# Convolution taps copied inside SBUF instead of through a DRAM scratch, and another order of residual loads behind the last mixer tile

## Chip, cores and metric

One Trainium2 chip, all 8 cores. Each core runs the same program on one batch element (4096 tokens of width 1024). The metric is device time in microseconds of the slowest core.

## What is computed

```
h = layer_norm(x) * (1 + sc1) + sh1
a_val, a_gate, u_pool, gate_a, gate_b = split(h @ w_in)      # 512, 512, 512, 1024, 1024 columns
ya = a_val * sigmoid(a_gate)
ya = causal_dwconv(ya, w_dw_a, b_dw_a)                       # depthwise, 31 taps, 512 channels
ya = silu(layer_norm(ya)) @ w_pw_a
yb = (causal_multiscale_pool(u_pool) @ w_pool per group) * pool_scale
mix = (sigmoid(gate_a) * ya + sigmoid(gate_b) * yb) @ w_out
x = layer_norm(ALPHA * x + g1 * mix)                         # x1 below
h = layer_norm(x) * (1 + sc2) + sh2
v, gt = split(causal_dwconv(h @ w_up, w_dw_f, b_dw_f))       # 3 taps
x = layer_norm(ALPHA * x + g2 * ((gelu(gt) * v) @ w_down))
```

The change touches the line with the 31 taps, and the loads that the sum `ALPHA * x + g1 * mix` of the last tile needs.

## The kernel before

**Two phases over 8 tiles of 512 tokens.** The mixer phase goes over all tiles first (to about 714 us of the profiled execution), then the channel phase (the gated MLP, "FFN" here) goes over all tiles again. Each engine has its program written out by hand, in order, and waits on semaphores; nothing is reordered. `Sig.at(it, k)` is the count that the k-th signal of tile `it` brings.

**A mixer tile on TensorE (PE):** four pairs of products with w_in for the gated channels (`proj`, L584, 16 matmuls a pair), four for the pooling branch, two gates, then `conv` (L597) for four chunks of 128 channels, then transposes and the output product of the tile before (`mix_out`, L665), gates and branches. Tile 0 has filler products instead (`idle_products`, L561) ahead of `conv`.

**How the convolution gets its operand.** VectorE (DVE) writes the gated rows of chunk c into `glu` (`gate_glu`, L1102), channels on partitions, even and odd tokens apart. `conv` wants them as `taps`: 16 channels times two token phases on 32 partitions, four copies of that at partition offsets 0, 32, 64 and 96, copy j shifted by j tokens, with a history of 12 further columns on the left. For that the chunk makes a round trip: ScalarE's queue stores it to a DRAM scratch `glu_d` (`store_glu`, L874, one transfer of 128 KB), and after its landing SyncE's queue (SP) loads it four times (`load_taps`, L327, four transfers of 134 KB, each 256 rows of 536 bytes). That is 16 loads a tile. The history of a tile comes from the columns that earlier tiles left in the scratch; a block of zeros stands ahead of the first.

**What stands on SP around it.** Ahead of the taps of tile t stand the four stores of finished x1 row blocks of tile t - 2 (`store_x1`, L334) and the row loads for tile t + 1 (`load_front`, L287); behind them SP waits for the last tap and issues `load_res` (L316). SP's transfers all go into one queue.

**Behind the last mixer tile.** PE goes on with FFN pairs 0 and 1, then `mix_out(last, s)` for s = 0 to 3, then FFN pairs 2, 3, 4, 5. Those take the PSUM banks that `mix_out(last, 0)` to `(last, 3)` filled; they are free once DVE has run `mix_res(last, s)` (L1070), which needs the residual rows in `xr[s]`. The rows come by `load_res(last, s)`, which must wait until the buffer's former content, x1 of the tile before, is stored (`store_x1(last - 1, s)`) and its statistics are taken (`mix_stats(last - 1, s)` on DVE). For s = 3 these statistics stand on DVE behind the second FFN pair. `load_up(n)` (L343) fetches FFN weights for pair n over the same SP queue.

Of the kernel before, what the change touches and what calls it, by code (L numbers as in the profile page):

```python
# [7 lines left out]
BF16 = mybir.dt.bfloat16  # L8
# [53 lines left out]
def build_nc(nt=NT):  # L62
# [23 lines left out]
    h2_d = dmid("h2", [S, D], BF16)  # L86
    glu_d = dmid("glu", [8 * P, PAD + S // 2], BF16)
    grow_d = dmid("grow", [1, D], F32)
# [55 lines left out]

    o_gs, o_r, o_y = take(4096), take(17280), take(8192)
    glu = at("glu", o_gs, [P, 4, 2, HB], BF16)
    zT = at("zT", o_gs, [P, 4, T], BF16)
# [31 lines left out]
    identf = at("identf", o_s, [P, NTAB])  # L179
    zeros = at("zeros", o_w, [P, 8, PAD], BF16)  # L180
    g1b = at("g1b", o_ln1, [P, D])
# [8 lines left out]
    def sig(name, per):  # L190
        return Sig(nc, es, name, per)
# [9 lines left out]
    q_x2 = [sig("q_x2_%d" % i, 16) for i in range(2)]  # L201
    q_zero = sig("q_zero", 16)
    q_glu = [sig("q_glu%d" % c, 16) for c in range(4)]
    q_tap = [sig("q_tap%d" % c, 64) for c in range(4)]
    q_x1 = [sig("q_x1_%d" % s, 16) for s in range(NSUB)]
# [23 lines left out]
    v_glu, v_var, v_z, v_pool, v_gate = sig("v_glu", 4), sig("v_var", 1), sig("v_z", 8), sig("v_pool", 4), sig("v_gate", 16)  # L229
    v_sum = sig("v_sum", 8)  # L230
    v_res, v_ln1, v_ap, v_ln2, v_ln0 = sig("v_res", 8), sig("v_ln1", 12), sig("v_ap", 8), sig("v_ln2", 12), sig("v_ln0", 12)
# [46 lines left out]
    def sync_program(e):  # L278
# [39 lines left out]
        def load_taps(it, c):  # L318
            if it == 0 and c == 0:
                e.wait_ge(q_zero.sem, 16)  # L320
                e.wait_ge(*t_mod.at(3, 0))
            if it > 0:
                e.wait_ge(*t_conv.at(it - 1, c))
            e.wait_ge(q_glu[c].sem, 16 * (it + 1))
            for j in range(4):
                x0 = it * HB + PAD - 12 - j
                e.dma_start(out=taps[32 * j:32 * j + 32, 8 * c:8 * c + 8, :],  # L327
                            in_=glu_d[2 * c * P:(2 * c + 2) * P, x0:x0 + 268].rearrange("(g p) t -> p g t", g=8)).then_inc(
                    q_tap[c].sem, 16)

# [18 lines left out]
        for s in range(NSUB):  # L349
            load_front(0, s)  # L350
        e.wait_ge(*p_set.at(0, 1))
        e.dma_start(out=glu_d[:, 0:PAD].rearrange("(c p) t -> p c t", p=P), in_=zeros[:, :, :]).then_inc(q_zero.sem, 16)

        for it in range(nt):
            if it == 1:
                for s in range(2, 4):
                    load_third(s)
            for c in range(4):
                load_taps(it, c)
                if it == 1 and c > 0:  # L360
# [12 lines left out]
            if it == 1:
                load_out_weight(7)
            if it > 0:
                for s in range(NSUB):
                    if s == 0:
                        e.wait_ge(q_tap[3].sem, 64 * (it + 1))
                    load_res(it - 1, s)
            if it == 1:  # L380
                e.wait_ge(*v_fold.at(0, 7))
                for i in range(2):
                    e.dma_start(out=ln1[:, i, :], in_=lnv_d[i:i + 1, :].broadcast_to([P, D])).then_inc(q_ln1.sem, 16)
            if 0 < it < last:
# [15 lines left out]
        load_res(last, 0)  # L400
        load_up(14)
        store_x1(last - 1, 2)
        load_res(last, 1)
        load_up(15)
        load_up(16)
        load_up(17)
        store_x1(last - 1, 3)
        load_res(last, 2)
        load_res(last, 3)

# [103 lines left out]
    def tensor_program(e):  # L514
# [75 lines left out]
        def conv(it, c, b):  # L590
            e.wait_ge(*free[b])
            e.wait_ge(q_tap[c].sem, 64 * (it + 1))
# [196 lines left out]
    def scalar_program(e):  # L789
# [63 lines left out]
        def conv_out(it, c):  # L853
# [8 lines left out]
            if it == 0:  # L862
                here = yb[:, 2 * c:2 * c + 2, :].rearrange("p h b -> p (h b)")
                if c == 0:
                    for k in range(4):
                        e.wait_ge(q_glu[k].sem, 16)
                if c > 1:
                    e.wait_ge(*v_sum.at(0, 2 * c - 3))
                e.activation(out=squared(0, c), in_=here, func=AF.Square)._wait_ge(
                    *a_conv.at(0, 2 * c + 1)).then_inc(a_sq.sem, 1)  # L870

        def store_glu(it, c):
            e.wait_ge(*v_glu.at(it, c))
            e.dma_start(out=glu_d[2 * c * P:(2 * c + 2) * P, PAD + it * HB:PAD + (it + 1) * HB].rearrange(  # L874
                "(p w) t -> p w t", w=2), in_=glu[:, c, :, :]).then_inc(
                q_glu[c].sem, 16)

# [29 lines left out]
        for it in range(nt):  # L907
            for c in range(4):
                if it > 0 and c in (0, 2):
                    e.wait_ge(*p_merge.at(it - 1, 5 if c == 0 else 6))  # L910
                e.activation(out=sc[:, sig_slot[c], :], in_=ps[:, glu_pair[c][1], :], func=AF.Sigmoid)._wait_ge(
                    *t_a1.at(it, 2 * c + 1)).then_inc(a_sig.sem, 1)
                if c > 0:
                    store_glu(it, c - 1)
# [4 lines left out]
            pool_in(it, 0)  # L919
            store_glu(it, 3)  # L920
            for g in range(1, 4):
                pool_in(it, g)
# [100 lines left out]
    def vector_program(e):  # L1023
# [75 lines left out]
        def gate_glu(it, c):  # L1099
            b = glu_pair[c][0]  # L1100
            e.wait_ge(*a_sig.at(it, c))
            e.tensor_tensor(out=glu[:, c, :, :], in0=by_phase(ps[:, b, :]), in1=by_phase(sc[:, sig_slot[c], :]),  # L1102
                            op=ALU.mult)._wait_ge(*t_a1.at(it, 2 * c)).then_inc(v_glu.sem, 1)
# [230 lines left out]
    def gpsimd_program(e):  # L1334
# [35 lines left out]
        def squares(it):  # L1370

            for c in range(4):
                here = yb[:, 2 * c:2 * c + 2, :].rearrange("p h b -> p (h b)")
                if c == 0:
                    for k in range(4):
                        e.wait_ge(q_glu[k].sem, 16 * (it + 1))
# [3 lines left out]
        e.memset(zeros[:, :, :], 0.0).then_inc(p_set.sem, 1)  # L1380
        e.memset(eps_t[:, :], EPS).then_inc(p_set.sem, 1)
# [7 lines left out]
        e.wait_ge(q_cols.sem, 16)  # L1389
        e.wait_ge(q_zero.sem, 16)  # L1390
        for it in range(nt):
# [3 lines left out]
            for g in range(4):  # L1395
# [130 lines left out]
def _prep_shared(w_ada, b_ada, w_in, w_dw_a, b_dw_a, ln_a_g, ln_a_b, w_pw_a, w_pool, pool_scale, w_out,  # L1526
# [79 lines left out]
```

## Time and profile before

| | us |
|---|---|
| three timed runs: lowest, median, highest | 1649.15, 1816.39, 1847.86 |
| the profiled execution | 1654.23 |
| its span, first to last instruction of the slowest core (core 6) | 1652.7 |
| spans of its eight cores | 1630.0 to 1652.7 |
| PE busy in the span | 1580.4 |

All times of the trace below are of core 6 and count from the start of its span. PE is TensorE's matmuls, SPq and ACTq are the DMA-issuing instructions of SyncE and ScalarE. A row of a timeline or of the chain begins with its start and its length in us.

### The profile page before, as it was taken

Reading aid. Unit: us, or ns where it says so; the run is one execution under the profiler, and the core shown is the slowest. Engines: PE = TensorE matmul, PEld = TensorE weight load, DVE = VectorE, ACT = ScalarE, POOL = GpSimd, SP = SyncE. Lnnn points to the kernel's source line nnn. Section 1 sums busy time; section 2 is a strip of 40 time slices with the busy share of each in tenths; the row PEclk is TensorE's granted clock in tenths of the full one; section 3 lists DMA queues with packets and bytes.
Section 4 is the critical chain, followed back from the end, with each engine's and each line's share of the span. In section 5 each row is a group of like instructions: output and inputs, shape, how many; then the busy total and the mean of one; then the engine's idle time right before and its main releaser. Section 6 shows DMA issues by size and latency. Waiting matters only on the chain.

```text
span 1652.7 us, 24987 instructions; the slowest of 8 cores (1630.0 to 1652.7 us)
## 1 busy us (share of the span) xinstructions
PE 1580.4 (96%) x8698; PEld 741.3 (45%) x8698; DVE 1235.6 (75%) x1775; ACT 864.1 (52%) x1655; POOL 572.9 (35%) x772
## 2 busy tenths in 40 slices
PE   2899999999999999989999999999999999999997
PEld 1444444454444445434444444444444444444443
DVE  2154787877778685869779698697696896985986
ACT  2365628273736464627538447366275374473550
POOL 1142443434343434426405224135043052241350
PEclk9899999999999999999999999999999999999999
DMA  9997676767576756997622112222222221122101
GB/s 173 160 191 198 155 165 126 183 132 173 125 180 128 169 129 168 221 180 186 204 90 90 51 64 90 64 70 84 69 79 70 90 89 41 75 90 64 65 1 64
DMA packets 128812, 196.04 MB, mean 119 GB/s; under 512 B 40112, under 2 KB 81328, under 8 KB 127152
## 3 DMA queue, kind: packets, MB, share of 16 engines
q1 hardware_dynamic: 107152, 151.71, 31.8%
q0 software_dynamic: 12832, 38.54, 15.2%
q10 hardware_dynamic: 8704, 4.20, 0.9%
q8 instruction: 71, 1.16, 0.3%
q14 instruction: 53, 0.43, 0.1%
HBM read 180.47 MB, written 56.14 MB: 143 GB/s over the span
## 4 chain that ended last, share of the span: by engine, by line
PE 77%; DMA 10%; DVE 5%; SPq 3%; ACT 2%; issue 2%; POOL 1%; DVEq 0%; ACTq 0%; POOLq 0%
PE ps L757 36%; PE ps L771 18%; PE ps L584 14%; PE ps L665 5%; DMA sb_win<-win 3%; SPq L327 3%; PE ps L642 2%; DMA glu<-sb_glu 2%; DMA sb_taps<-glu 2%; DVE sb_xr L1060 1%; DMA sb_xr<-x 1%; DMA x<-sb_xr 1%; DVE sb_xr L1058 1%; DVE sb_sc L1112 1%; DVE sb_sc L1109 1%
## 5 line engine op out<-in xcount | busy, mean ns | idle before, releaser
L757 PE MATMUL ps<-sb_hT,sb_wup 128*128 128x512 bf16 x2816 | 612.2, 380 | 7.9 <-DVE sb_xr L1070 7.9
L757 PEld LDWEIGHTS ps<-sb_hT,sb_wup 128*128 128x128 bf16 x2816 | 275.7, 98 | 342.9 <-DVE sb_xr L1070 8.7
L584 PE MATMUL ps<-sb_hT,sb_win 128*128 128x512 bf16 x1792 | 400.2, 381 | 3.8 <-DMA sb_win<-win 2.2
L771 PE MATMUL ps<-sb_wdn,sb_gT 128*128 128x512 bf16 x1408 | 305.4, 379 | 1.6 <-DVE sb_sc L1282 1.3
L584 PEld LDWEIGHTS ps<-sb_hT,sb_win 128*128 128x128 bf16 x1792 | 174.0, 98 | 217.4 <-issue 8.5
L1473 POOL TENSOR_TENSOR sb_gT<-sb_yg,sb_sc 128x512 bf16<-128x512 f32 x176 | 224.1, 1275 | 55.5 <-ACT sb_yg L985 55.5
L771 PEld LDWEIGHTS ps<-sb_wdn,sb_gT 128*128 128x128 bf16 x1408 | 137.7, 98 | 168.1 <-DVE sb_sc L1282 1.8
L1462 POOL TENSOR_TENSOR sb_mg<-sb_sc 128x512 bf16<-128x512 f32 x64 | 104.7, 1637 | 261.5 <-DVE sb_sc L1112 261.4
L999 ACT ACTIVATE sb_yg<-ps,sb_cols 128x512 f32<-128x512 f32 x176 | 137.8, 783 | 63.8 <-PE ps L757 63.6
L999 ACT ACTIVATE sb_sc<-ps,sb_cols 128x512 f32<-128x512 f32 x176 | 136.1, 773 | 41.8 <-PE ps L757 30.0
L1279 DVE SCALAR_TENSOR_TENSOR sb_sc<-ps,sb_cols,sb_sc 128x511 f32<-128x511 f32 x176 | 130.9, 744 | 23.0 <-ACT sb_stash L1002 22.0
L985 ACT ACTIVATE sb_yg<-sb_yg 128x512 f32<-128x512 f32 x176 | 111.1, 631 | 70.0 <-POOL sb_yg L1482 42.3
L1482 POOL TENSOR_TENSOR sb_sc<-sb_sc,sb_carry 128x2 f32<-128x2 f32 x154 | 30.0, 195 | 331.1 <-DVE sb_sc L1282 329.2
L1279 DVE SCALAR_TENSOR_TENSOR sb_yg<-ps,sb_cols,sb_yg 128x511 f32<-128x511 f32 x176 | 131.0, 744 | 9.1 <-ACT sb_stash L1002 7.1
L1282 DVE SCALAR_TENSOR_TENSOR sb_yg<-ps,sb_cols,sb_yg 128x510 f32<-128x510 f32 x176 | 131.8, 749 | 6.2
L1282 DVE SCALAR_TENSOR_TENSOR sb_sc<-ps,sb_cols,sb_sc 128x510 f32<-128x510 f32 x176 | 131.8, 749 | 6.2
L1035 DVE BATCH_NORM_STATS2 sb_st<-sb_xr 128x6 f32<-128x512 f32 x184 | 116.4, 675 | 2.3 <-DMA sb_xr<-x 1.9
L665 PE MATMUL ps<-sb_wout,sb_mg 128*128 128x512 bf16 x512 | 113.1, 379 | 0.6 <-POOL sb_mg L1462 0.6
L893 ACT ACTIVATE sb_sc<-ps 128x512 f32<-128x512 f32 x128 | 68.9, 598 | 74.7 <-POOL sb_mg L1462 66.8
L793 ACT ACTIVATE sb_lnt<-sb_mv,sb_eps_t 128x1 f32<-128x1 f32 (+1 forms) x40 | 11.8, 295 | 179.0 <-DVE sb_mv L1318 178.8
L1482 POOL TENSOR_TENSOR sb_yg<-sb_yg,sb_carry 128x2 f32<-128x2 f32 x154 | 30.0, 195 | 206.3 <-DVE sb_yg L1282 206.3
L1058 DVE SCALAR_TENSOR_TENSOR sb_xs<-sb_xs,sb_mv,sb_ln2g 128x1024 f32<-128x1024 f32 x31 | 39.8, 1284 | 69.2 <-ACT sb_rs L794 69.2
(123 smaller groups left out, 1618.8 us busy)
## 6 DMA issues: line engine op xcount, KB each, us to landing
sb_xr<-x SPq DMA_DIRECT2D x64, 512.0 KB, 5.9
sb_xs<-x SPq DMA_DIRECT2D x60, 512.0 KB, 4.2
sb_taps<-glu SPq DMA_DIRECT2D x128, 134.0 KB, 5.8
x<-sb_xr SPq DMA_DIRECT2D x32, 512.0 KB, 3.5
out<-sb_xs SPq DMA_DIRECT2D x31, 512.0 KB, 2.6
wsc<-wff POOLq DMA_DIRECT2D x21, 512.0 KB, 6.4
sb_win<-win POOLq DMA_DIRECT2D x14, 512.0 KB, 34.6
sb_wup<-wsc SPq DMA_DIRECT2D x14, 512.0 KB, 13.8
```

Source lines behind the costliest of these rows:

```text
L584: mm = e.matmul(ps[:, b, :], lhsT=win[:, k, kc, :], rhs=hT[it % 2][:, kc, :], start=(kc == 0), stop=(kc == KC - 1))
L665: mm = e.matmul(ps[:, b, :], lhsT=mg[:, kc, s * P:(s + 1) * P], rhs=wout[:, kc, h * 512:(h + 1) * 512], start=(kc == 0), stop=(kc == KC - 1))
L757: mm = e.matmul(ps[:, b, :], lhsT=wup[n][:, w, kc, :], rhs=hT[0][:, kc, :], start=(kc == 0), stop=(kc == KC - 1))
L771: mm = e.matmul(ps[:, b, :], lhsT=gT[:, n, s * P:(s + 1) * P], rhs=wdn[:, n, h * 512:(h + 1) * 512], start=(n == 0), stop=(n == NFF - 1))
L893: e.activation(out=sc[:, 2 * (j % 3) + w, :], in_=ps[:, pair[w], :], func=AF.Sigmoid)._wait_ge(*t_g.at(it, 2 * j + w)).then_inc(a_gate.sem, 1)
L985: e.activation(out=yg[n % NY], in_=yg[n % NY], func=AF.Gelu_apprx_tanh).then_inc(a_gelu.sem, 1)
L999: e.activation(out=(yv, yg)[w][n % NY], in_=ps[:, b, :], func=AF.Identity, scale=u_col(C_WDWF, 2, ch), bias=cols[:, C_BDWF + ch:C_BDWF + c ...
L1035: e.bn_stats(out=st[:, s, a, :], in_=rows[:, a * 512:(a + 1) * 512]).then_inc(sg.sem, 1)
L1279: e.scalar_tensor_tensor(out=y[:, 1:T], in0=ps[:, b, 0:T - 1], scalar=u_col(C_WDWF, 1, ch), in1=y[:, 1:T], op0=ALU.mult, op1=ALU.add)._wai ...
L1282: e.scalar_tensor_tensor(out=y[:, 2:T], in0=ps[:, b, 0:T - 2], scalar=u_col(C_WDWF, 0, ch), in1=y[:, 2:T], op0=ALU.mult, op1=ALU.add)._wai ...
L1462: e.tensor_tensor(out=mg[:, j, :], in0=sc[:, q, :], in1=sc[:, q + 1, :], op=ALU.add)._wait_ge(*v_gate.at(it, 2 * j + 1)).then_inc(p_merge. ...
L1473: e.tensor_tensor(out=gT[:, n, :], in0=yg[n % NY], in1=yv[n % NY], op=ALU.mult)._wait_ge(*a_gelu.at(it, n)).then_inc(p_g.sem, 1)
```

## The change

The store and the scratch are gone. `load_taps` copies from `glu` in SBUF to `taps` in SBUF: for each of the four shifts one transfer per token phase, so eight a chunk and 32 a tile, each 128 rows of 536 bytes into 16 partitions (every second one of a block of 32). For the rows to come out in the order that `taps` wants, the columns of w_in that make the gated channels are dealt anew on the host. The history is now kept in SBUF: `hist` takes the last 16 columns of `glu` at the end of a tile, and is copied ahead of `glu` at the start of the next (two small copies a tile on DVE). What waited for a store's landing now waits for taps or for `hist`. Behind the last mixer tile SP's order is another one, and on DVE `mix_stats(last - 1, 3)` moves from behind FFN pair 1 to behind pair 0.

```diff
         def load_taps(it, c):
             if it == 0 and c == 0:
-                e.wait_ge(q_zero.sem, 16)
                 e.wait_ge(*t_mod.at(3, 0))
             if it > 0:
                 e.wait_ge(*t_conv.at(it - 1, c))
-            e.wait_ge(q_glu[c].sem, 16 * (it + 1))
+            if c == 0:
+                e.wait_ge(*v_hist.at(it, 0))
+            e.wait_ge(*v_glu.at(it, c))
             for j in range(4):
-                x0 = it * HB + PAD - 12 - j
-                e.dma_start(out=taps[32 * j:32 * j + 32, 8 * c:8 * c + 8, :],
-                            in_=glu_d[2 * c * P:(2 * c + 2) * P, x0:x0 + 268].rearrange("(g p) t -> p g t", g=8)).then_inc(
-                    q_tap[c].sem, 16)
+                for w in range(2):
+                    e.dma_start(out=taps[32 * j + w:32 * j + 32:2, 8 * c:8 * c + 8, :],
+                                in_=glu[:, c, w, 4 - j:272 - j]).then_inc(q_tap[c].sem, 16)
...
         load_up(13)
         store_x1(last - 1, 1)
         load_res(last, 0)
-        load_up(14)
         store_x1(last - 1, 2)
         load_res(last, 1)
+        store_x1(last - 1, 3)
+        load_res(last, 2)
+        load_up(14)
+        load_res(last, 3)
         load_up(15)
         load_up(16)
         load_up(17)
-        store_x1(last - 1, 3)
-        load_res(last, 2)
-        load_res(last, 3)
...
-        def store_glu(it, c):
-            e.wait_ge(*v_glu.at(it, c))
-            e.dma_start(out=glu_d[2 * c * P:(2 * c + 2) * P, PAD + it * HB:PAD + (it + 1) * HB].rearrange(
-                "(p w) t -> p w t", w=2), in_=glu[:, c, :, :]).then_inc(
-                q_glu[c].sem, 16)
...
+            if it == 0:
+                e.wait_ge(*p_set.at(0, 0))
+            else:
+                e.wait_ge(*v_hist.at(it - 1, 1))
+            e.tensor_copy(out=glu[:, :, :, 0:PAD], in_=hist[:, :, :, :])._wait_ge(*t_a1.at(it, 0)).then_inc(v_hist.sem, 1)
             gate_glu(it, 0)
...
             gate_glu(it, 3)
+            if it < last:
+                e.wait_ge(*v_hist.at(it, 0))
+                e.tensor_copy(out=hist[:, :, :, :], in_=glu[:, :, :, HB:HB + PAD])._wait_ge(*v_glu.at(it, 3)).then_inc(
+                    v_hist.sem, 1)
...
+                if it == 0 and n == 0:
+                    mix_stats(last - 1, 3)
                 if it == 0 and n == 1:
-                    mix_stats(last - 1, 3)
                     for s in range(NSUB):
                         mix_res(last, s)
                         mix_norm(last, s)
...
-    win = np.ascontiguousarray(np.concatenate([chunk_cols(w_in[0], n) for n in order], axis=1))
+    by_group = np.arange(P).reshape(8, 16).T.ravel()
+    w_mix = w_in[0].copy()
+    w_mix[:, :8 * P] = w_in[0][:, :8 * P].reshape(D, 8, P)[:, :, by_group].reshape(D, 8 * P)
+    win = np.ascontiguousarray(np.concatenate([chunk_cols(w_mix, n) for n in order], axis=1))
```

On SP, behind the last mixer tile, this stands before the change from the last but two row stores on (`x` is x1 in DRAM; `sb_xr_90` to `_93` are the buffers `xr[0]` to `xr[3]`; `sb_wup_80` to `_83` the weights of FFN pairs 14 to 17):

```order
L334 DMA x<-sb_xr_91 128x1024
L316 DMA sb_xr_90<-x 128x1024
L343 DMA sb_wup_80<-wsc 128x2x1024
L334 DMA x<-sb_xr_92 128x1024
L316 DMA sb_xr_91<-x 128x1024
L343 DMA sb_wup_81<-wsc 128x2x1024
L343 DMA sb_wup_82<-wsc 128x2x1024
L343 DMA sb_wup_83<-wsc 128x2x1024
L334 DMA x<-sb_xr_93 128x1024
L316 DMA sb_xr_92<-x 128x1024
L316 DMA sb_xr_93<-x 128x1024
```

The store of `xr[3]` stands behind the weights of pairs 15 to 17. On the same engine, in the same place, this stands after it:

```order
L331 DMA x<-sb_xr_91 128x1024
L313 DMA sb_xr_90<-x 128x1024
L331 DMA x<-sb_xr_92 128x1024
L313 DMA sb_xr_91<-x 128x1024
L331 DMA x<-sb_xr_93 128x1024
L313 DMA sb_xr_92<-x 128x1024
L340 DMA sb_wup_80<-wsc 128x2x1024
L313 DMA sb_xr_93<-x 128x1024
L340 DMA sb_wup_81<-wsc 128x2x1024
L340 DMA sb_wup_82<-wsc 128x2x1024
L340 DMA sb_wup_83<-wsc 128x2x1024
```

All stores and residual loads now stand ahead of the weights of pairs 15 to 17, and only pair 14's stand between the last two loads.

In an ordinary mixer tile, on SP, before the change (the last two row loads of the tile, the taps, the first residual load):

```order
L287 DMA sb_xr_92<-x 128x1024
L287 DMA sb_xr_93<-x 128x1024
L327 DMA sb_taps<-glu 32x8x268 x16
L316 DMA sb_xr_90<-x 128x1024
```

and after it:

```order
L284 DMA sb_xr_92<-x 128x1024
L284 DMA sb_xr_93<-x 128x1024
L325 DMA sb_taps<-sb_glu 16x8x268 x32
L313 DMA sb_xr_90<-x 128x1024
```

The place is the same; 16 issues have become 32, with half the rows in each.

## Rows read from the trace of the kernel before

**Rows 1.** The page's first part, PE's share: busy us, share, instructions.

```profile
PE 1580.4 (96%) x8698; PEld 741.3 (45%) x8698; DVE 1235.6 (75%) x1775; ACT 864.1 (52%) x1655; POOL 572.9 (35%) x772
```

**Rows 2.** What PE waited for, whole span: us in total, times, longest.

```profile
PE ps L597 <- DMA sb_taps<-glu: 13.6, 10, 3.4
PE ps L757 <- DVE sb_xr L1070: 7.9, 1, 7.9
```

**Rows 3.** The same list for 35 to 110 us, then 110 to 200 us.

```profile
PE ps L597 <- DMA sb_taps<-glu: 4.7, 4, 1.7
...
PE ps L597 <- DMA sb_taps<-glu: 3.4, 1, 3.4
```

**Rows 4.** SP's timeline in tile 6: start, length of the run of issues, count.

```profile
555.14 3.00 SPq L287 DMA_DIRECT2D sb_xr<-x  x2
560.95 9.28 SPq L327 DMA_DIRECT2D sb_taps<-glu  x16
```

**Rows 5.** DVE's and PE's timelines of that tile; in brackets the wait before.

```profile
559.37 0.64 DVE L1102 TENSOR_TENSOR sb_glu<-ps,sb_sc 128x512 bf16<-128x512 f32 x1
...
577.38 1.06 PE L597 MATMUL ps<-sb_taps,sb_wt 128*32 128x256 bf16 x32 [1.60 <-DMA sb_taps<-glu]
```

**Rows 6.** Line L327, 550 to 590 us: duration ns min/median/max, then issue to landing.

```profile
L327 SPq DMA_DIRECT2D sb_taps<-glu x16: 325/452/908, 560.9 to 569.6; - x16
...
DMA to landing us min/median/max: 4.0/5.9/7.6
```

**Rows 7.** SP's issues of 128 rows each: L334 whole span, L316 in tile 6.

```profile
L334 SPq DMA_DIRECT2D x<-sb_xr x32: 319/326/332, 207.4 to 789.6; - x32
...
L316 SPq DMA_DIRECT2D sb_xr<-x x4: 352/374/383, 577.4 to 578.8; - x4
```

**Rows 8.** DMA packets, 568 to 573 us (taps alone are moving).

```profile
DMA packets 1954, 0.99 MB, mean 197 GB/s; under 512 B 115, under 2 KB 1954, under 8 KB 1954
```

**Rows 9.** Stretches: start:end, length, PE busy (matmuls), granted clock, DMA share, GB/s.

```profile
66.19:81.04 14.85, 10.12 (x145) 0.77 0.82 144
166.40:177.03 10.63, 7.18 (x162) 0.84 0.93 244
332.78:338.40 5.62, 5.59 (x162) 1.00 0.39 62
...
745.00:750.00 5.00, 5.00 (x13) 0.51 0.90 148
568.00:573.00 5.00, 5.00 (x28) 1.00 1.22 197
579.00:583.00 4.00, 4.00 (x38) 1.00 1.00 405
```

**Rows 10.** The chain that ended last: start, length, what.

```profile
56.08 10.47 DMA glu<-sb_glu
...
715.47 16.59 DMA x<-sb_xr
...
732.12 11.93 DMA sb_xr<-x
...
744.89 20.13 PE ps L757 x81
...
960.28 75.97 PE ps L757 x352
```

**Rows 11.** SP's and DVE's timelines behind the last mixer tile.

```profile
711.39 2.14 SPq L343 DMA_DIRECT2D sb_wup<-wsc  x3
716.46 15.99 SPq L316 DMA_DIRECT2D sb_xr<-x  x2
...
722.40 1.25 DVE L1070 SCALAR_TENSOR_TENSOR sb_xr<-sb_xr,ps 128x512 f32<-128x512 f32 x2
...
744.14 1.28 DVE L1070 SCALAR_TENSOR_TENSOR sb_xr<-sb_xr,ps 128x512 f32<-128x512 f32 x2 [8.60 <-DMA sb_xr<-x]
```

**Rows 12.** Span and mean granted clock of another core.

```profile
core 3: 1642.1 us, clock 0.994
```

More of the change, by code:

```diff
@@ L86, in build_nc @@
     h2_d = dmid("h2", [S, D], BF16)
-    glu_d = dmid("glu", [8 * P, PAD + S // 2], BF16)
     grow_d = dmid("grow", [1, D], F32)
@@ L143, in build_nc @@
     hT = [at("hT0", o_h0, [P, KC, T], BF16), at("hT1", o_h1, [P, KC, T], BF16)]
-    o_gs, o_r, o_y = take(4096), take(17280), take(8192)
-    glu = at("glu", o_gs, [P, 4, 2, HB], BF16)
+    o_gs, o_r, o_y = take(4352), take(17280), take(8192)
+    glu = at("glu", o_gs, [P, 4, 2, PAD + HB], BF16)
+    hist = sb("hist", [P, 4, 2, PAD], BF16)
     zT = at("zT", o_gs, [P, 4, T], BF16)
@@ L179, in build_nc @@
     identf = at("identf", o_s, [P, NTAB])
-    zeros = at("zeros", o_w, [P, 8, PAD], BF16)
     g1b = at("g1b", o_ln1, [P, D])
@@ L201, in build_nc @@
     q_x2 = [sig("q_x2_%d" % i, 16) for i in range(2)]
-    q_zero = sig("q_zero", 16)
-    q_glu = [sig("q_glu%d" % c, 16) for c in range(4)]
-    q_tap = [sig("q_tap%d" % c, 64) for c in range(4)]
+    q_tap = [sig("q_tap%d" % c, 128) for c in range(4)]
     q_x1 = [sig("q_x1_%d" % s, 16) for s in range(NSUB)]
@@ L229, in build_nc @@
     v_glu, v_var, v_z, v_pool, v_gate = sig("v_glu", 4), sig("v_var", 1), sig("v_z", 8), sig("v_pool", 4), sig("v_gate", 16)
-    v_sum = sig("v_sum", 8)
+    v_sum, v_hist = sig("v_sum", 8), sig("v_hist", 2)
     v_res, v_ln1, v_ap, v_ln2, v_ln0 = sig("v_res", 8), sig("v_ln1", 12), sig("v_ap", 8), sig("v_ln2", 12), sig("v_ln0", 12)
@@ L350, in sync_program @@
             load_front(0, s)
-        e.wait_ge(*p_set.at(0, 1))
-        e.dma_start(out=glu_d[:, 0:PAD].rearrange("(c p) t -> p c t", p=P), in_=zeros[:, :, :]).then_inc(q_zero.sem, 16)
         for it in range(nt):
@@ L377, in sync_program @@
                     if s == 0:
-                        e.wait_ge(q_tap[3].sem, 64 * (it + 1))
+                        e.wait_ge(q_tap[3].sem, 128 * (it + 1))
                     load_res(it - 1, s)
@@ L591, in conv @@
             e.wait_ge(*free[b])
-            e.wait_ge(q_tap[c].sem, 64 * (it + 1))
+            e.wait_ge(q_tap[c].sem, 128 * (it + 1))
             for h in range(2):
@@ L864, in conv_out @@
                 if c == 0:
+                    e.wait_ge(*v_hist.at(0, 1))
                     for k in range(4):
-                        e.wait_ge(q_glu[k].sem, 16)
+                        e.wait_ge(q_tap[k].sem, 128)
                 if c > 1:
@@ L912, in scalar_program @@
                     *t_a1.at(it, 2 * c + 1)).then_inc(a_sig.sem, 1)
-                if c > 0:
-                    store_glu(it, c - 1)
                 if it == 1 and c == 0:
@@ L918, in scalar_program @@
                     normalise(2, c - 1)
-            pool_in(it, 0)
-            store_glu(it, 3)
-            for g in range(1, 4):
+            for g in range(4):
                 pool_in(it, g)
@@ L1101, in gate_glu @@
             e.wait_ge(*a_sig.at(it, c))
-            e.tensor_tensor(out=glu[:, c, :, :], in0=by_phase(ps[:, b, :]), in1=by_phase(sc[:, sig_slot[c], :]),
+            e.tensor_tensor(out=glu[:, c, :, PAD:PAD + HB], in0=by_phase(ps[:, b, :]), in1=by_phase(sc[:, sig_slot[c], :]),
                             op=ALU.mult)._wait_ge(*t_a1.at(it, 2 * c)).then_inc(v_glu.sem, 1)
@@ L1373, in squares @@
                 here = yb[:, 2 * c:2 * c + 2, :].rearrange("p h b -> p (h b)")
-                if c == 0:
-                    for k in range(4):
-                        e.wait_ge(q_glu[k].sem, 16 * (it + 1))
+                if c < 2:
+                    if it < last:
+                        e.wait_ge(*v_hist.at(it, 1))
+                    e.wait_ge(q_tap[2 * c].sem, 128 * (it + 1))
+                    e.wait_ge(q_tap[2 * c + 1].sem, 128 * (it + 1))
                 e.tensor_tensor(out=squared(it, c), in0=here, in1=here, op=ALU.mult)._wait_ge(
                     *a_conv.at(it, 2 * c + 1)).then_inc(p_sq.sem, 1)
-        e.memset(zeros[:, :, :], 0.0).then_inc(p_set.sem, 1)
+        e.memset(hist[:, :, :, :], 0.0).then_inc(p_set.sem, 1)
         e.memset(eps_t[:, :], EPS).then_inc(p_set.sem, 1)
@@ L1389, in gpsimd_program @@
         e.wait_ge(q_cols.sem, 16)
-        e.wait_ge(q_zero.sem, 16)
         for it in range(nt):
@@ L1412, in gpsimd_program @@
                     for c in range(4):
-                        e.wait_ge(q_tap[c].sem, 64)
+                        e.wait_ge(q_tap[c].sem, 128)
                     load_in(8)
```

## The prediction, made blind

> **What bounds the kernel now.** I read the page first: PE is busy for 1580.4 us of a span of 1652.7 [rows 1], so whatever the other engines do, only the 72 us in which PE stands still can be given back, the start of the kernel among them. Then the list of what PE waited for [rows 2]: the taps of the convolution (13.6 us in ten waits) and one wait of 7.9 us in the channel phase, on DVE's `mix_res`. Those two are the places that the change touches. Cut by stretches [rows 3], 4.7 us of the taps' waits fall in tile 0, 3.4 in tile 1, so 5.5 in the six tiles after.
>
> An ordinary tile (tile 6) shows why the taps are late [rows 4, 5]. SP is through with the row loads at 558.1, and then stands until 560.95, since the first chunk's store must land before its taps may be loaded. The 16 issues take 9.3 us. The fourth chunk's `conv` was ready to run at 575.8 and ran at 577.4. Two more limits lie close behind. From issue to landing a tap load took 4.0 to 7.6 us [rows 6]. And the queue is full: with taps alone moving, 1954 packets less the 115 small ones landed in 5 us [rows 8], 368 rows a microsecond, which makes 11.1 us for the 16 x 256 = 4096 rows of a tile. It is not bytes that fill it: at a share of 1.22 the engines moved 197 GB/s, while residual rows of 4096 bytes went at 405 [rows 9].
>
> A wait costs PE more than its length. In tile 1 the convolution and the transposes behind it took 10.63 us at a mean granted clock of 0.84, and the same 162 matmuls in tile 3, with no wait, 5.62 at 1.00 [rows 9]: 5.0 us for a wait of 3.4. Behind the wait of 7.9 us PE ran at 0.51, the lower of its two levels [rows 9]: 81 matmuls took 20.13 us, where 352 in a row take 75.97 (0.216 each, so 17.5 for 81) [rows 10]: 2.6 us more.
>
> **The change part by part: the taps.** Removed: 32 stores and the landing that SP waited for. Added: 16 more issues a tile on SP. Rows to copy: as many as before, 32 x 128 = 4096. The trace shows no copy from SBUF to SBUF and no issue of this shape, so both are bounded.
>
> Issue: transfers of 128 rows took 0.33 us (row stores) and 0.37 (residual loads) [rows 7]; the taps of before, 256 rows each, 0.45 in the middle, 0.33 at least [rows 6]. With 0.04 between two, 32 issues take 11.8 us at 0.33 and 15.7 at 0.45. SP starts at 558.1 instead of 560.95, as the fourth gated chunk is there by 560.0 [rows 5] and the others before it. The last issue then ends at 570.0 or at 573.8; before it was 570.2. So the wait that goes is nearly eaten by the doubled issue: at 0.33 nothing is lost, at 0.45 SP becomes the limit.
>
> Drain: the queue of 4096 rows, started 2.8 us earlier and without the store's 1024 pieces in between, is through by about 558.1 + 11.1 = 569.2, and a little more for the way from issue to first packet, if a row costs what it costs now. So the last landing comes 4.0 to 5.9 us behind the last issue, as in an emptier queue [rows 6]: 574.0 to 575.9 at the short issue, 577.8 to 579.7 at the long one. Needed: 575.8. I take the short issue, since the new transfers have the row count of rows 7 and not of rows 6. For tiles 2 to 7 that gives back 5.0 of 5.5 us; the other end is a loss of up to 2.3 us in each of six tiles, 14.
>
> The taps of one transfer land in 32 neighbouring partitions, and they move at half the rate of a load that lands in 128 [rows 9]. The Trainium skill (SBUF — State Buffer, "Door 1: The DMA port swizzle") says that partitions 0 to 31 reach only eight of SBUF's sixteen DMA ports; the trace agrees, with 197 GB/s against 405. By that rule the 16 partitions of the new transfers, every second one of the same block, still have those eight ports, the 11.1 us stay, and a source in SBUF saves no drain; by a rule of bytes alone the drain would be 5.4 us (2.2 MB at 405), and the sum the same, since SP's issue is then last.
>
> Tile 0: the second chunk's store took 10.47 us to land [rows 10], as weight loads filled the queue, so SP could start late. The copies can be issued that much earlier, but share the queue with those loads until about 66; most of their 11.1 us of rows is still to go then, as before, less what slipped through and less the stores' own share. I take 3.0 of it; the ends are 0 and 7.0 (4.7 of waits, and 10.12 us of PE at a clock of 0.77, of which 2.3 are the clock's) [rows 3, 9]. Tile 1: SP has row loads and weights between the chunks, so its last issue comes no earlier; the queue is shorter. I take 3.5 of the 5.0; ends 0 and 5.0.
>
> DVE gets two copies of 128 elements a tile. They stand ahead of `gate_glu(it, 0)` and behind `gate_glu(it, 3)`; what hides them is that SP is busy with row loads until 558.1 while the chunks are gated from some 4 us before 560.0 on. A few tenths there cost nothing; without that cover they would delay the first tap by as much. POOL's and ScalarE's squares now wait for taps, which `conv`, their source, needs anyway. ScalarE loses 32 issues and is not late anywhere near.
>
> **The order behind the last mixer tile.** Before, the store of `xr[3]` was issued at 715.47 behind three weight loads [rows 11] and took 16.59 us to land, the load behind it 11.93 [rows 10]; DVE's last `mix_res` ran at 744.14 after 8.6 us of waiting [rows 11], and PE with it. Now the store has no weights of pairs 15 to 17 ahead of it. 512 KB move in 1.3 us at 405 GB/s [rows 9], so the store is through some 3 to 4 us behind its issue, by about 719. The load may go once DVE has also taken its statistics, now behind FFN pair 0, that is 2.9 us (pair 1) ahead of 722.40 [rows 11]: 719.5. With pair 14's 512 KB ahead it lands by about 725, or 732 if it takes the 11.93 of before. DVE's four `mix_res` with their statistics come every 2.8 us from 722.40 on [rows 11], the last at 730.8, or at 732. PE needs it 7.9 us before 744.89, at 737.0 [rows 2, 10]. There are 4 us of room, so the wait and its clock go: 10.5, of which I take 10. The statistics moved ahead of pair 1 on DVE delay that pair by 1.4 us, to 722.4 at its end; `mix_out(last, 3)` writes its banks behind three such products and is likely later; what cover lacks there would cost up to 1.4. What is late next: the weights of pairs 14 to 17, now behind the rows; PE comes to pair 14 twelve pairs of 3.45 us (16 x 0.216) behind pair 2, some 40 us later.
>
> **The sum.** 3.0 + 3.5 + 5.0 + 10 = 21.5 us, so 1654.2 becomes 1632.7. The cores agree: core 3 ended 10.6 us earlier than core 6 [rows 12], having no wait of 7.9, and gains by the taps alone. The profiled execution lies 5 us above the lowest of the three timed runs, and far from their median of 1816, which belongs to disturbed executions; the forecast is for an undisturbed one: **1630**.
>
> **Rivals.** (a) SP becomes the limit: 32 issues at 0.45 us. Against it rows 7, for it that a copy reshapes 128 partitions into 16 x 8. Tiles 2 to 7 then lose 4 to 14 us instead of gaining 5, tile 1 gains nothing: 1654.2 - 13 + 8 = 1649. The Trainium skill (DMA: Bandwidth & Descriptors, "Rules for kernel authors") says to coalesce small transfers into large ones; the change does the opposite, halving 134 KB. No row here shows transfers of half the size.
> (b) The residual rows stay late: the last load took 11.93 us for 512 KB with no weights issued ahead of it for 18 us [rows 10, 11], so these transfers may be slow in themselves, as where all cores store and load at once. Then the 10 us stay: 1643.
> (c) Slower than before: the copy itself is slow, reads and writes of 16 DMA engines meeting on the same ports of SBUF. A row costs an engine 16 / 368 = 43 ns now. From about 59 ns the last tap lands more than 1.3 us late in each of eight tiles and the 10 us are gone; at 85, double, the rows take 22.3 us, 8.5 late a tile: 1654.2 + 68 - 10 = 1712. Against it: the write side stays as it is, and the source rows are spread over all 128 partitions.
> (d) All goes, tile 0's clock too: 7.0 + 5.0 + 5.5 + 10.5 = 28, 1626, or 1621 beside the lowest run.
>
> **How the numbers follow.** Forecast 0.60 (1620 to 1642), (a) 0.14, (b) 0.12, (c) 0.06, (d) 0.08. A range of 1613 to 1654 leaves out (c), the bad end of (a) and the best of (d), under 0.2. About 2% is what a measurement of this kernel tells from no change; 21.5 us are 1.3%. Faster by over 2% (below 1616 to 1621) needs (d) and a little more: 0.07. Slower needs (c) at over 72 ns a row: 0.06. Within 2%: 0.87.
>
> **What would show it.** Issues of taps near 0.33 us each, the last before 571 in a tile like tile 6; no wait of `conv` from tile 2 on, 2 us in tile 0; the last residual load landing before 732 and no wait on `mix_res`. A landing time above 8 us, or issues of 0.45, would make it wrong.

## Result and profile after

The changed kernel takes 1693.11 us in the median of four runs (1692.73 to 1696.0). Here and in all ratios below, executions in which a die ran disturbed are left out, which leaves 1649.15 and 1649.56 for before, and in some of those that stay, pairs of cores still show a mean clock near 0.977 instead of 0.994. The ratio is **1.0268**, 95% interval [1.0252, 1.0285]: slower by 2.7%, where 1630 was forecast with a range up to 1654.

The profiled execution took 1692.73 us; its slowest core is core 4, where that of before was core 6. The page and the list of what PE waited for, against [rows 1, 2]:

```profile
span 1691.2 us, 24954 instructions; the slowest of 8 cores (1678.5 to 1691.2 us)
...
PE 1585.5 (94%) x8554; PEld 751.9 (44%) x8698; DVE 1237.5 (73%) x1790; ACT 866.2 (51%) x1655; POOL 569.4 (34%) x772
```

```profile
PE ps L592 <- DMA sb_taps<-sb_glu: 48.2, 16, 6.0
```

The waits on taps grew from 13.6 to 48.2 us, two in each tile; the wait on `mix_res` is gone. In the chain that ended last, SP's issues of taps grew from 2.6% of the span to 8.7%. Tile 6 shows how, against [rows 4 to 6]. DVE's, SP's and PE's timelines, and the issues of that tile (duration in ns min/median/max):

```profile
593.08 0.65 DVE L1088 TENSOR_TENSOR sb_glu<-ps,sb_sc 128x512 bf16<-128x512 f32 x1
```

```profile
588.71 2.73 SPq L284 DMA_DIRECT2D sb_xr<-x  x2
591.64 21.46 SPq L325 DMA_DIRECT2D sb_taps<-sb_glu  x32
```

```profile
609.57 1.06 PE L592 MATMUL ps<-sb_taps,sb_wt 128*32 128x256 bf16 x32 [1.06 <-DMA sb_taps<-sb_glu]
614.74 1.90 PE L592 MATMUL ps<-sb_taps,sb_wt 128*32 128x256 bf16 x32 [4.12 <-DMA sb_taps<-sb_glu]
616.57 3.59 PE L567 MATMUL ps<-sb_identb,sb_xb 128*128 128x128 bf16 x32
```

```profile
L325 SPq DMA_DIRECT2D sb_taps<-sb_glu x32: 547/598/1114, 591.6 to 612.5; - x32
...
DMA to landing us min/median/max: 2.1/2.1/3.7
```

SP starts before the fourth chunk is gated (593.7), so the store's landing is indeed saved. But it then issues for 21.5 us, 0.67 a transfer, where it took 9.3 for 16 before. The last issue ends 19.4 us behind the gated rows, against 10.2 before, and the matmuls of the last two chunks wait 5.2 us for their taps. A transfer lands 2.1 us after its issue (5.9 before), and the DMA engines are busy for a share of only 0.38. Windows of the taps alone, and of the convolution with its transposes (columns as in [rows 9]):

```profile
600.00:610.00 10.00, 8.94 (x111) 4.91 (x113) 2.18 (x4) 9.44 (x13) 7.58 (x7) 1.00 0.38 99
```

```profile
606.58:620.16 13.58, 8.40 (x161) 7.19 (x162) 5.87 (x7) 10.03 (x19) 7.71 (x8) 0.76 0.55 177
```

The queue that was at a share of 1.22 with 197 GB/s [rows 9] is at 0.38 with 99. The second window is the work that took 5.62 us at full clock in tile 3 of before [rows 9]: 13.58 less 5.62 less 5.18 of waits leaves 2.8 us that the lower clock behind the waits took in this tile (0.76 over the whole window).

At the transition DVE's four `mix_res` now follow one another with waits under 1 us, against 8.60 in [rows 11], and PE goes through without one, at a clock of 1.00 between 770 and 790 us:

```profile
771.90 1.27 DVE L1056 SCALAR_TENSOR_TENSOR sb_xr<-sb_xr,ps 128x512 f32<-128x512 f32 x2
...
782.05 1.28 DVE L1056 SCALAR_TENSOR_TENSOR sb_xr<-sb_xr,ps 128x512 f32<-128x512 f32 x2 [0.68 <-DMA sb_xr<-x]
```

The balance of the spans, 1691.2 - 1652.7 = +38.5: waits on taps +34.6; the transition -10.5 (7.9 of wait, and the 2.6 of clock that the prediction read behind it). The 14.4 that remain are a figure by subtraction. Most of them can be seen: the same matmuls of the convolution and of the transposes, the work right behind the waits, kept PE busy for 54.6 us in all before and for 67.6 after, 13.0 more at the lower clock. Before, then after (busy us, then mean ns of one):

```profile
L597 PE MATMUL ps<-sb_taps,sb_wt 128*32 128x256 bf16 x1024 | 34.2, 288 | 13.8 <-DMA sb_taps<-glu 13.6
L572 PE MATMUL ps<-sb_identb,sb_xb 128*128 128x128 bf16 x288 | 20.4, 237 | 0.7 <-ACT sb_sc L893 0.7
```

```profile
L592 PE MATMUL ps<-sb_taps,sb_wt 128*32 128x256 bf16 x1024 | 39.4, 310 | 48.2 <-DMA sb_taps<-sb_glu 48.2
L567 PE MATMUL ps<-sb_identb,sb_xb 128*128 128x128 bf16 x288 | 28.2, 287 | 0.7 <-ACT sb_sc L883 0.7
```

### The profile page after: what moved, and what is told of

It reads as the page before. It is cut to its first block, busy times and chain, and to the rows that moved or that the text cites. A ratio compares the mean times of both kernels' runs of the same rounds, so it can differ in the third digit from the quotient of the medians.

```text
span 1691.2 us, 24954 instructions; the slowest of 8 cores (1678.5 to 1691.2 us)
## 1 busy us (share of the span) xinstructions
PE 1585.5 (94%) x8554; PEld 751.9 (44%) x8698; DVE 1237.5 (73%) x1790; ACT 866.2 (51%) x1655; POOL 569.4 (34%) x772
## 4 chain that ended last, share of the span: by engine, by line
PE 77%; SPq 9%; DVE 5%; DMA 5%; issue 2%; ACT 1%; POOL 0%; DVEq 0%; POOLq 0%; ACTq 0%
PE ps L752 35%; PE ps L766 18%; PE ps L579 11%; SPq L325 9%; PE ps L660 6%; PE ps L637 3%; DMA sb_ada_b<-wada 2%; DVE sb_xr L1046 1%; PE ps L567 1%; DMA sb_x<-x 1%; DMA sb_taps<-sb_glu 1%; PE ps L592 1%; DVE sb_st L1021 1%; DVE sb_sc L1098 1%; DVE sb_xr L1044 1%
## 5 line engine op out<-in xcount | busy, mean ns | idle before, releaser
L579 PE MATMUL ps<-sb_hT,sb_win 128*128 128x512 bf16 x1752 | 394.7, 380 | 5.0 <-DVE sb_g1b L1174 1.2
```

Of the source, the lines that this page charges most:

```text
L579: mm = e.matmul(ps[:, b, :], lhsT=win[:, k, kc, :], rhs=hT[it % 2][:, kc, :], start=(kc == 0), stop=(kc == KC - 1))
```

## Experiments

Theory 1: SP's time for an issue, about 0.6 us for each of the 32, sets when the taps arrive. Theory 2: the copies inside SBUF are slow themselves. Two questions came on top: what makes an issue cost 0.6, and what the new order is worth by itself.

**The order alone.** The kernel before, with only these lines of the change:

```diff
-        load_up(14)
         store_x1(last - 1, 2)
         load_res(last, 1)
+        store_x1(last - 1, 3)
+        load_res(last, 2)
+        load_up(14)
+        load_res(last, 3)
         load_up(15)
...
+                if it == 0 and n == 0:
+                    mix_stats(last - 1, 3)
```

> The kernel before with SP's new order behind the last mixer tile and the earlier statistics of its last rows, taps as before. Theory (the order is a gain by itself, the taps' issue is the whole loss): TensorE's wait of 7.9 us on mix_res at the start of the second phase goes, with the half-clock stretch behind it; about 10 us less than before, 1639 to 1645, ratio 0.993 to 0.997. Rival (the gain at the transition comes from the lighter DMA queue of the copied taps): the wait stays, same time as before within 3 us, ratio 0.998 to 1.002.

The ratio to before is 0.9944 [0.9912, 0.9976]. The wait on `mix_res` is on no list; taps kept 11.3 us of waits on its slowest core. A second series on another chip:

> The order alone a second time, beside the pairs on one chip: ratio 0.991 to 0.998 again, 1639 to 1645.

It gave 0.9973 [0.9926, 1.002], an interval that reaches past 1. So a gain of about half a per cent, shown by one series of two; the wait on `mix_res` is absent in both.

**Two issuers.** The odd phase's transfers from ScalarE:

```diff
-                for w in range(2):
-                    e.dma_start(out=taps[32 * j + w:32 * j + 32:2, 8 * c:8 * c + 8, :],
-                                in_=glu[:, c, w, 4 - j:272 - j]).then_inc(q_tap[c].sem, 16)
+                e.dma_start(out=taps[32 * j:32 * j + 32:2, 8 * c:8 * c + 8, :],
+                            in_=glu[:, c, 0, 4 - j:272 - j]).then_inc(q_tap[c].sem, 16)
...
+        def odd_taps(it, c):
...
+                    odd_taps(it, c - 1)
...
```

> The changed kernel with the odd time phase's 16 transfers of a tile issued by ScalarE and the even ones' 16 by SyncE. Theory 1 (SyncE's issue at about 0.64 us a transfer is the limit): SyncE needs 16 x 0.64 = 10 us a tile and is done before the taps are wanted; TensorE's waits on taps fall from 48 us to under 10, the clock stays up, and the time is 1630 to 1645, unless ScalarE's 10 us of issues a tile hold up its own work. Theory 2 (the copies themselves are slow: SBUF to SBUF rows of 536 B on the DMA engines): two issuers change nothing, waits of 30 us or more, 1680 to 1695.

With the same copies, bytes and rows the waits on taps fall from 48.2 to 1.4 us, as theory 1 has it and theory 2 forbids. An issue costs about the same on both engines. PE's list, then the two lines' issues:

```profile
PE ps L602 <- DVE sb_sc L1146: 12.5, 6, 2.1
...
PE ps L591 <- DMA sb_taps<-sb_glu: 1.4, 2, 0.8
```

```profile
L324 SPq DMA_DIRECT2D sb_taps<-sb_glu x128: 547/604/3062, 50.0 to 663.0; - x128
...
L876 ACTq DMA_DIRECT2D sb_taps<-sb_glu x128: 553/625/1643, 52.2 to 659.3; - x128
```

The ratio to before is 1.0046 [1.0023, 1.0069], not under 1. ScalarE's issues stand between its activations and hold them up (issues of line L876 are 4% of the chain), and PE waits instead for DVE's sums, 12.5 us in six waits. My 1630 to 1645 missed that; the expectation named the condition without a price. ScalarE's timeline in tile 5:

```profile
490.94 0.60 ACT L882 ACTIVATE sb_ub<-ps 128x512 f32<-128x512 f32 x1 [3.17 <-PE ps L578]
491.07 2.52 ACTq L876 DMA_DIRECT2D sb_taps<-sb_glu  x4
493.63 1.57 ACT L882 ACTIVATE sb_ub<-ps 128x512 f32<-128x512 f32 x3 [2.09 <-issue]
```

**Pairs of chunks.** The taps of two chunks in one transfer, 16 a tile of 256 rows:

```diff
+            if c % 2 == 1:
+                for j in range(4):
+                    for w in range(2):
+                        e.dma_start(out=taps[32 * j + w:32 * j + 32:2, 8 * c - 8:8 * c + 8, :],
+                                    in_=glu[:, c - 1:c + 1, w, 4 - j:272 - j]).then_inc(q_tap[c].sem, 16)
...
```

> The changed kernel with the taps of two chunks in one transfer: 16 transfers of 256 rows a tile, begun after the second and the fourth chunk. Theory 1a (an issue has a large fixed part: 0.6 us for 128 rows, 0.7 to 0.8 for 256): 16 x 0.8 = 13 us instead of 21, but half of it only after the fourth chunk; waits of TensorE fall to 10 to 25 us, 1640 to 1665. Theory 1b (the issue goes by rows, 0.6 per 128, so 1.2 for 256): nothing is gained and the later start costs; 1690 to 1710. Theory 2 (the copies are slow, not the issue): same bytes and rows, later start, 1690 to 1710, but with issues of 0.8 us or less.

Issue of 256 rows, landing, and PE's wait:

```profile
L326 SPq DMA_DIRECT2D sb_taps<-sb_glu x128: 565/626/3742, 52.2 to 660.1; - x128
...
DMA to landing us min/median/max: 3.2/5.1/11.4
```

```profile
PE ps L594 <- DMA sb_taps<-sb_glu: 8.1, 7, 2.3
```

Twice the rows cost 0.03 us more, so the price is nearly all per transfer (I had expected 0.7 to 0.8). The ratio is 1.0012 [0.9974, 1.0049]: with the same bytes and rows in half the transfers, the loss of 2.7% is gone.

**A probe of forms**, one form a chunk:

```diff
+                    if c == 1:
+                        e.dma_start(out=taps[32 * j + 16 * w:32 * j + 16 * w + 16, 8:16, :],
+                                    in_=glu[:, 1, w, 4 - j:272 - j]).then_inc(q_tap[1].sem, 16)
+                    if c == 2:
+                        e.dma_start(out=taps[:, 16 + 2 * j + w, :],
+                                    in_=glu[:, 2, w, 4 - j:272 - j]).then_inc(q_tap[2].sem, 16)
+                    if c == 3:
+                        for r in range(2):
+                            e.dma_start(out=taps[32 * j + w:32 * j + 32:2, 24 + 4 * r:28 + 4 * r, :],
+                                        in_=glu[64 * r:64 * r + 64, 3, w, 4 - j:272 - j]).then_inc(q_tap[3].sem, 16)
...
```

> A look at the issue time by form, one form a chunk; the data of chunks 1 and 2 are dealt otherwise than the convolution wants, so the output is not the reference's. Chunk 0: 128 rows from 128 partitions into 8 rows of every second of 32 partitions, as changed (0.60 us). Chunk 1: the same into 16 partitions in a row; if the stride of two partitions sets the price it falls to 0.35 to 0.45, else 0.60. Chunk 2: 128 rows, one of each partition, into 128 partitions; if the regrouping into few partitions sets the price 0.33 to 0.40, else 0.60. Chunk 3: the changed form cut into halves of 64 rows; if the price goes by rows 0.30 to 0.35, if it is fixed 0.55 to 0.60. Theory 1 wants TensorE's waits to follow the sum of SyncE's issue times (8 x each form, 16 for chunk 3), theory 2 wants them unchanged at 48 us.

Chunks 0 to 3 in order:

```profile
L326 SPq DMA_DIRECT2D sb_taps<-sb_glu x64: 557/598/1093, 47.0 to 717.2; - x64
...
L329 SPq DMA_DIRECT2D sb_taps<-sb_glu x64: 547/598/5303, 52.6 to 723.0; - x64
...
L332 SPq DMA_DIRECT2D sb_taps<-sb_glu x64: 464/601/1869, 62.9 to 728.5; - x64
...
L336 SPq DMA_DIRECT2D sb_taps<-sb_glu x128: 586/594/2401, 68.1 to 739.5; - x128
```

From SBUF to SBUF every form tried costs 0.6 us: neither other target partitions, nor leaving the regrouping out, nor half the rows makes it cheaper. With 40 issues a tile PE waited 85.5 us for taps, and the span was 1727.4 us.

**All four chunks in one transfer**, 8 a tile of 512 rows:

```diff
+            if c == 3:
+                for j in range(4):
+                    for w in range(2):
+                        e.dma_start(out=taps[32 * j + w:32 * j + 32:2, :, :],
+                                    in_=glu[:, :, w, 4 - j:272 - j]).then_inc(q_tap[3].sem, 16)
...
```

> The changed kernel with the taps of all four chunks in one transfer: 8 transfers of 512 rows a tile, all of them after the fourth chunk. Theory 1 (an SBUF to SBUF issue costs SyncE about 0.6 us whatever its rows; 64, 128 and 256 rows measured 0.594, 0.598 and 0.626): 8 x 0.65 = 5 us and some 5 to 7 us of landing, 10 to 12 us after the last gated rows, where TensorE comes for them some 18 us after these; waits on taps under 5 us in all, no slower than the pairs, 1630 to 1645, ratio 0.987 to 0.996. Rival (the later start costs more than the issues give, or a 512-row issue takes 1 us or more): waits of 15 us or more, 1655 or above.

The ratio is 1.0102 [1.0069, 1.0136]: my expectation missed, the rival held. Issue, landing and wait:

```profile
L326 SPq DMA_DIRECT2D sb_taps<-sb_glu x64: 577/924/2802, 59.2 to 663.0; - x64
...
DMA to landing us min/median/max: 3.7/7.7/10.2
```

```profile
PE ps L594 <- DMA sb_taps<-sb_glu: 29.7, 8, 9.4
```

Here the queue is the limit again. In tile 6 SP could begin only with the fourth chunk, at 571.37, and was through with its issues after 7.0 us; PE had its taps at 585.82: 4096 rows in 14.4 us, no quicker than the 11.1 at the rate of [rows 8]. In between the copies moved 190 GB/s at a share of 1.20, as the loads of before did (197 at 1.22):

```profile
573.00:583.00 10.00, 10.00 (x77) 4.93 (x75) 5.58 (x12) 6.34 (x10) 5.74 (x7) 1.00 1.20 190
```

Tiles 0 and 1 alone waited 7.9 and 9.4.

**The same shape from DRAM.** The kernel before, each tap transfer cut in two for every second partition:

```diff
-                e.dma_start(out=taps[32 * j:32 * j + 32, 8 * c:8 * c + 8, :],
-                            in_=glu_d[2 * c * P:(2 * c + 2) * P, x0:x0 + 268].rearrange("(g p) t -> p g t", g=8)).then_inc(
-                    q_tap[c].sem, 16)
+                for w in range(2):
+                    e.dma_start(out=taps[32 * j + w:32 * j + 32:2, 8 * c:8 * c + 8, :],
+                                in_=glu_d[2 * c * P:(2 * c + 2) * P, x0:x0 + 268].rearrange(
+                                    "(g p w) t -> w p g t", g=8, w=2)[w]).then_inc(q_tap[c].sem, 16)
...
```

> The kernel before (taps from the DRAM rows) with each of its 16 tap transfers a tile cut into two of 128 rows for every second of 32 partitions, so 32 a tile in the shape of the change but from DRAM; SyncE's old order. Theory 1a (the source in SBUF is what makes an issue cost 0.6 us): 0.33 to 0.45 us an issue, 11 to 15 us a tile; TensorE's tap waits stay near those of before (14 to 25 us), 1645 to 1665. Theory 1b (the shape, or the count of 32, makes it): 0.6 us an issue, 20 us a tile behind the store as well; waits of 50 us or more, 1690 to 1710.

```profile
L328 SPq DMA_DIRECT2D sb_taps<-glu x256: 555/600/1689, 65.0 to 741.3; - x128
```

The ratio is 1.051 [1.0491, 1.0529], with 65.5 us of waits on taps: theory 1b, with a time above its range. So a copy from SBUF to SBUF isn't needed for 0.6 us. To separate count and shape, each chunk of the kernel before was cut another way:

```diff
+                    if c == 0:
+                        e.dma_start(out=taps[32 * j:32 * j + 32, 4 * w:4 * w + 4, :],
+                                    in_=rows[:, 4 * w:4 * w + 4, :]).then_inc(q_tap[0].sem, 16)
+                    if c == 1:
+                        e.dma_start(out=taps[32 * j + 16 * w:32 * j + 16 * w + 16, 8:16, :],
+                                    in_=rows[16 * w:16 * w + 16, :, :]).then_inc(q_tap[1].sem, 16)
+                    if c == 2:
+                        e.dma_start(out=taps[32 * j + w:32 * j + 32:2, 16:24, :],
+                                    in_=rows[w:32:2, :, :]).then_inc(q_tap[2].sem, 16)
...
```

> A look at the issue time of tap transfers from DRAM by form, in the kernel before (SyncE's old order). Chunk 0: each of the four transfers cut by groups, 4 rows of each of 32 partitions; chunk 1: cut into 16 partitions in a row, 8 rows of each; chunk 2: cut into every second of 32 partitions; chunk 3: whole as before, 8 rows of each of 32 partitions (0.45 us). If the count of SBUF partitions sets the price, chunks 1 and 2 take 0.60 us and chunk 0 0.45 or less. If the stride over partitions sets it, chunk 2 alone takes 0.60. If it is the run of eight issues one behind the other, whatever their shape, chunks 0, 1 and 2 all take 0.60 from the second or third on and chunk 3 stays at 0.45.

Chunk 3 (whole), then 0, 1, 2:

```profile
L329 SPq DMA_DIRECT2D sb_taps<-glu x32: 332/452/1197, 75.4 to 706.9; - x32
...
L332 SPq DMA_DIRECT2D sb_taps<-glu x64: 319/432/2275, 61.9 to 695.1; - x64
...
L335 SPq DMA_DIRECT2D sb_taps<-glu x64: 323/431/792, 66.3 to 699.6; - x64
...
L338 SPq DMA_DIRECT2D sb_taps<-glu x64: 567/600/1523, 70.1 to 704.6; - x64
```

From DRAM, eight issues in a row or 16 partitions cost 0.43; taking every second row and partition costs 0.60. Either that stride or a copy from SBUF to SBUF is enough, and the changed form, which has both, pays once. A source in SBUF alone is not enough: the row stores [rows 7] have one and cost 0.33. Why the two forms cost what they do is not shown; all transfers of these probes move rows of 536 bytes.

**The taps alone**: the changed kernel with SP's old order and the old place of `mix_stats`.

```diff
+        load_up(14)
         store_x1(last - 1, 2)
         load_res(last, 1)
-        store_x1(last - 1, 3)
-        load_res(last, 2)
-        load_up(14)
-        load_res(last, 3)
...
-                if it == 0 and n == 0:
-                    mix_stats(last - 1, 3)
```

> The changed kernel with SyncE's order behind the last mixer tile and the place of the last statistics as before. If the two edits add up (order alone gave ratio 0.994, about 9 us): 1700 to 1705, ratio 1.031 to 1.036, and TensorE waits on mix_res again, 5 to 10 us. If the copied taps alone have made the transition quick: 1691 to 1695, and no such wait.

The ratio is 1.0381 [1.0363, 1.04], and neither expectation held in full. The wait on `mix_res` stood in the kernel before on four of eight cores (1, 2, 4 and 6, with 7.2 to 9.0 us), with the order alone and in the changed kernel on none, and here on two, cores 3 and 6:

```profile
PE ps L752 <- DVE sb_xr L1056: 1.6, 1, 1.6
...
PE ps L752 <- DVE sb_xr L1056: 6.0, 1, 6.0
```

So the wait can stand with late taps too, and it went wherever the order was the new one. Whether late taps alone make room for the row loads on some cores is not shown: the trace is of an execution of 1758.28 us in which all cores had mean clocks of 0.92 to 0.97, and a slower PE leaves the loads more time as well.

The 1.1% between this kernel and the changed one go along with a lower clock: in its timed runs most cores had a mean of 0.96 to 0.97, in the changed kernel 0.973 to 0.983. The four cores of its timed runs with a mean clock of 0.98 or more ended between 1678.9 and 1694.8, such cores of the changed kernel between 1678.5 and 1691.2. What the order is worth on top of the copied taps isn't settled by this run.

**Pairs with the last odd phase on ScalarE**, and the pairs again beside it:

```diff
-                    for w in range(2):
+                    for w in range(2 if c == 1 else 1):
...
+            pool_in(it, 0)
+            odd_taps(it)
...
```

> The pairs (16 transfers of 256 rows a tile), with the odd phase's 4 transfers of the second pair issued by ScalarE where it issued the last store of gated rows before. Theory 1 (SyncE's issues behind the fourth chunk are what TensorE still waits for, 8 us in the pairs): the last taps land some 2.5 us earlier, waits on taps under 3 us, time 2 to 10 us under the pairs and under the order alone, 1628 to 1640. Rival (ScalarE's 2.6 us of issues a tile hold up its own work by as much, as with the odd phase split): 1640 to 1655.

> The pairs a second time, on the chip of the other two. In its first profile one die's cores took 1634 us at a clock of 0.995 and the other's 1650 at 0.978. If the lower clock was a disturbance: 1637 to 1645, ratio 0.990 to 0.996. If the pairs bring it: 1652 to 1657 again.

The ratios to before are 0.9991 [0.9957, 1.0025] for the split and 1.0017 [0.9985, 1.005] for the pairs, and neither beats the order alone. The split missed its expectation: PE still waited 7.3 us for taps on its slowest core, and the time, 1655.5 in the median, came out at the top of the rival's range. By cores at a clock of 0.985 or more, the pairs took 1633.5 us in the mean and the pairs split 1633.2, the order alone 1635.8, before 1639.6 on the same chip. But such cores were a third of all with the pairs and four tenths with the split, against six tenths with the order alone and two thirds before, and the slowest core counts. The pairs' times came out as the second branch of their expectation had it, most at 1653 to 1656; but since before has such cores too, whether the copies draw the lower clock stays open.

## Why the prediction was wrong

**The issue of the new transfers: the step that failed.** I took 0.33 us from row transfers of 128 rows [rows 7] and 0.45 as the bad end [rows 6]; it is 0.598. Both ends came from the idea that an issue is priced by its rows. 64, 128 and 256 rows cost 0.594, 0.598 and 0.626; what counts is the copy from SBUF to SBUF, or the stride over rows and partitions. Neither form is in the trace of before, but a nearer transfer than both of my rows is, and I passed over it: the store out of the same `glu`, the one that the change removes. Its issue on ScalarE took 0.52 us, above my bad end:

```profile
L874 ACTq DMA_DIRECT2D glu<-sb_glu x32: 520/521/572, 52.6 to 641.1; - x32
```

By my own working 32 issues at 0.52, with 0.04 between two, end at 576.0 and land at 580.0 to 581.9, 4 to 6 us late in each of six tiles: an estimate, but a loss of 25 us or more instead of a gain of 5. At the 0.67 that was measured from one issue to the next, the same working puts the last issue 19.5 us behind the gated rows instead of 10.0 (19.4 in the trace), and its landing 2.1 us later at 581.6, 5.8 late. The 5 us to be won in tiles 2 to 7 became 35.7 us of waits, 6.0 a tile (48.2 less 5.3 and 7.2 in tiles 0 and 1). So the way the sum was worked held, and the price of an issue in it did not. The prediction's own sign of being wrong, issues of 0.45, is what came, and more.

**Rival (a)** named the place and the mechanism at a chance of 0.14, and priced it with the same wrong end, at 1649. The Trainium skill's rule to coalesce (DMA: Bandwidth & Descriptors, "Rules for kernel authors") was set beside it; the traces agree for one step: pairs of chunks, half the transfers with the same bytes, took 48.2 us of waits to 8.1. The next step, all four chunks in one, brought 29.7 back, as it starts later and fills the queue.

**The drain** was feared for nothing. With issues this slow the queue does not fill in an ordinary tile (a share of 0.38), and landing took 2.1 us instead of the forecast's 4.0 to 5.9. Rival (c) is out: two issuers took the waits away with the same copies. A source in SBUF saves no drain: in the one run that fills the queue the copies moved at 190 GB/s, the loads of before at 197. The Trainium skill's eight ports for these partitions (SBUF — State Buffer, "Door 1: The DMA port swizzle") would have it so, and the trace agrees. But the rows are of 536 bytes in both, against 4096 in the loads at 405 [rows 9], and no run here tells the ports from the short rows.

**Tiles 0 and 1** were to give 3.0 and 3.5 us. They waited 5.3 and 7.2, against 4.7 and 3.4 [rows 3].

**The clock** was in the sum as a gain only; behind longer waits it cost 13 to 14 us.

**The order** was forecast at 10. The wait of 7.9 us is gone from the trace and the clock behind it is up; in the kernel before it gave 0.6% (9 us) by itself in one series and 0.3% (4 us, not clear of none) in the other. The step held for the wait. I added it to the taps' term as if each were independent, and whether that is so isn't shown.

**DVE's copies** took 0.20 us each; in tile 6 the first was done at 588.5, while SP was busy with row loads until 591.4, as forecast.

## What to carry to other kernels

Count the issues before the bytes: here 32 transfers in a row were limited by the engine that issues them, and a transfer cut in two cost two issues of 0.6 us, with 64 rows or with 256. Where a form of transfer (source, target, strides) has no row in the trace, look for the transfer that shares most of that form, not the one with the same number of rows, and leave the price open upward or measure that one form first. Moving issues to another engine is not free: on ScalarE they held up its activations. And before two savings are added, ask what each leaves of the other.

## What the runs showed of the hardware

SP's median issue time, by form: rows of 4096 bytes, 128 of them, 0.33 to 0.37 us [rows 7]; from DRAM, 536-byte rows, 128 of them 0.43, 256 of them 0.45; every second row and partition 0.60; SBUF to SBUF 0.59 to 0.63 for 64 to 256 rows (0.625 from ScalarE, with 128). The store of 256 rows of 512 bytes from SBUF to DRAM took ScalarE 0.52. With 512 rows from SBUF to SBUF it rose to 0.92, in a run where landing took 7.7 us.

The clock can fall without PE standing still. Two cores of one execution of the pairs, 0 and 6, at 100 to 200 us:

```profile
100.00:200.00 100.00, 89.50 (x574) 43.81 (x580) 63.34 (x105) 62.52 (x95) 34.01 (x29) 1.00 0.75 180
```

```profile
100.00:200.00 100.00, 96.85 (x521) 44.34 (x526) 56.96 (x93) 56.77 (x85) 31.87 (x27) 0.81 0.81 183
```

The busier core had the lower clock and did fewer matmuls. On core 6 PE was busy without a gap from 80 to 86 us, and the granted clock went from 1.00 to 0.81 in that time, between the two levels seen elsewhere:

```profile
82.00:84.00 2.00, 2.00 (x11) 0.94 (x10) 0.32 (x1) 0.60 (x1) 1.71 (x3) 1.00 0.92 123
84.00:85.00 1.00, 1.00 (x6) 0.44 (x5) 0.00 (x0) 0.15 (x1) 0.86 (x2) 0.86 1.09 164
85.00:86.00 1.00, 1.00 (x6) 0.39 (x5) 0.00 (x0) 0.45 (x1) 0.64 (x1) 0.81 0.97 147
```

It stayed there in every stretch up to 240 us. In this execution four cores, 2, 3, 6 and 7, ran at 0.81 over these 100 us, and ended some 15 to 20 us later; the cause is open.
